# Cumulated decays of an SSM layer scanned as rows and laid over the partitions by DMA, with GpSimd's pooling sums between the two halves

## What was changed

- VectorE makes the cumulated decays with a scan over 16 rows of 128 tokens, twice, in place of TensorE's triangular products.
- GpSimd's DMA queue stores these rows to DRAM and loads them back laid over all 128 partitions, 1 MB for each half, into `r_all` and `lnrow`. Two loads of layer-norm rows into `lnrow` (`ln_rows("ln0")`) move behind the last reader of these values.
- TensorE's 32 spreading products and three small products are dropped.
- For the first half the mask is added in place, four heads at a time, with no wait for the exponentials; the second half keeps the `seg` buffer and its waits.
- GpSimd's pooling sums wait in addition until `lmat` of the first half is finished (`lmat_ready` 2).

```diff
+        acs_rows = nc.dram_tensor("acs_rows", (HEADS, S), F32, kind="Internal").ap()
+        acs_all = (r_all[:, :].rearrange("p (h s) -> p h s", h=HEADS),
+                   lnrow[:, :, :].rearrange("p a (b s) -> p (a b) s", s=P))
...
             pool.dma_start(pool_w_sb[:, :, :], A["pool_w"][0].rearrange("g c d -> c g d")).then_inc(sem("poolw_landed"), 16)
-            ln_rows("ln0")
+            pool.wait_ge(sem("acs_ready"), 2)
+            pool.dma_start(acs_rows[:, :], small[0:16, 3, :]).then_inc(sem("poolw_landed"), 16)
+            pool.wait_ge(sem("poolw_landed"), 32)
+            for j in range(2):
+                pool.dma_start(acs_all[j], acs_rows[:, j * P:(j + 1) * P].rearrange("(o h) s -> o h s", o=1)
+                               .to_broadcast([P, HEADS, P])).then_inc(sem("acs_landed"), 16)
             pool.wait_ge(sem("pad_zero"), 3)
             pool.wait_ge(sem("even_evac"), 8)
+            pool.wait_ge(sem("lmat_ready"), 2)
             src = u_pad
...
+            pool.wait_ge(sem("seg_done"), 8)
+            pool.wait_ge(sem("eacs_done"), 4)
+            ln_rows("ln0")
...
             def even_head(j):
                 if j == 0:
-
-                    pe.wait_ge(sem("tok_ready"), 1)
-                    pe.wait_ge(sem("fixed"), 1)
-                    for c in range(2):
-                        pe.matmul(PS[:, 0, 64 + 16 * c:80 + 16 * c], triu, tok[:, c, 16:32], start=True, stop=True)
-                    pe.matmul(PS[:, 0, 96:112], ones[:, :], tok[:, 0, 16:32], start=True, stop=True)\
-                        .then_inc(sem("acs_done"), 1)
...
-            def even_bcast(j):
...
-                for h in range(HEADS):
-                    last = pe.matmul(PS[:, h // 4, (h % 4) * P:(h % 4) * P + P],
-                                     tok[:, j, 16 + h:17 + h].to_broadcast([P, P]), triu, start=True, stop=True)
-                    if h % 4 == 3:
-                        last.then_inc(sem("acs_bcast"), 1)
...
-                        last = act.activation(lmat[:, h, :], seg[:, (h % 4) * P:(h % 4) * P + P], ACT.Exp,
+                        last = act.activation(lmat[:, h, :], seg[:, (h % 4) * P:(h % 4) * P + P] if j else acs_all[0][:, h, :], ACT.Exp,
                                               bias=neg_acs[:, j, h:h + 1])
...
                         if q == 0:
+                            act.wait_ge(sem("acs_landed"), 32)
                             act.wait_ge(sem("pool_diff"), 4)
-                        act.activation(e_acs[:, 4 * q:4 * q + 4, :], PS[:, q, :].rearrange("p (h s) -> p h s", h=4), ACT.Exp)\
+                        act.activation(e_acs[:, 4 * q:4 * q + 4, :], acs_all[1][:, 4 * q:4 * q + 4, :], ACT.Exp)\
                            .then_inc(sem("eacs_done"), 1)
...
+            for j in range(2):
+                cols = slice(j * P, (j + 1) * P)
+                dve.tensor_tensor_scan(small[0:16, 3, cols], small[0:16, 1, cols], small[0:16, 1, cols], 0.0, ALU.add, ALU.bypass)\
+                   .then_inc(sem("acs_ready"), 1)
...
             def even_bcast(j):
                 for q in range(4):
-                    dve.wait_ge(sem("acs_bcast"), 4 * j + q + 1)
-                    if 4 * j + q:
-                        dve.wait_ge(sem("exp_done"), 4 * j + q)
-                    dve.tensor_tensor(seg.rearrange("p (h s) -> p h s", h=4), PS[:, q, :].rearrange("p (h s) -> p h s", h=4),
+                    dve.wait_ge(sem("acs_landed"), 32)
+                    if j and q:
+                        dve.wait_ge(sem("exp_done"), 4 + q)
+                    four = acs_all[j][:, 4 * q:4 * q + 4, :]
+                    dve.tensor_tensor(seg.rearrange("p (h s) -> p h s", h=4) if j else four, four,
                                       cst("ssm_mask").rearrange("p (o s) -> p o s", o=1).to_broadcast([P, 4, P]), ALU.add)\
                        .then_inc(sem("seg_done"), 1)
```

More of the change, by code:

```diff
@@ L774, in even_small @@
             def even_small(_):
-                pe.wait_ge(sem("da_ready"), 1)
+                pe.wait_ge(sem("acs_ready"), 2)
                 for j in range(2):
@@ L779, in even_small @@
                         o = 32 * j + 16 * q
-                        last = pe.transpose(PS[:, 0, o:o + 16], small[0:16, q, j * P:(j + 1) * P], ident[0:16, 0:16])
+                        last = pe.transpose(PS[:, 0, o:o + 16], small[0:16, 3 * q, j * P:(j + 1) * P], ident[0:16, 0:16])
                 last.then_inc(sem("tok_turned"), 1)
@@ L794, in even_head @@
                 if j == 0:
-                    pe.wait_ge(sem("tok_ready"), 1)
-                    pe.wait_ge(sem("fixed"), 1)
-                    for c in range(2):
-                        pe.matmul(PS[:, 0, 64 + 16 * c:80 + 16 * c], triu, tok[:, c, 16:32], start=True, stop=True)
-                    pe.matmul(PS[:, 0, 96:112], ones[:, :], tok[:, 0, 16:32], start=True, stop=True)\
-                        .then_inc(sem("acs_done"), 1)
-                if j == 0:
                     pe.wait_ge(sem("xbc_ready"), 6)
@@ L856, in even_pool @@
                     pe.wait_ge(sem("pool_diff"), 4)
-                    pe.wait_ge(sem("poolw_landed"), 16)
+                    pe.wait_ge(sem("poolw_landed"), 32)
                 else:
@@ L864, in even_pool @@
                 if i == 1:
-                    pe.wait_ge(sem("seg_done"), 8)
-                    pe.wait_ge(sem("eacs_done"), 4)
+                    pe.wait_ge(sem("tok_ready"), 1)
+                    pe.wait_ge(sem("b_tok_ready"), 1)
+                    pe.wait_ge(sem("cb_ready"), 1)
                     pe.wait_ge(sem("pool_lo_ready"), 1)
@@ L870, in _ @@
             for step, arg in EVEN_STEPS:
-                {"proj": even_proj, "small": even_small, "head": even_head, "bcast": even_bcast, "state": even_state,
+                {"proj": even_proj, "small": even_small, "head": even_head, "bcast": lambda _: None, "state": even_state,
                  "y": even_y, "pool": even_pool}[step](arg)
@@ L1301, in even_head @@
                 if j == 0:
-                    act.wait_ge(sem("acs_ready"), 2)
+                    act.wait_ge(sem("acs_ready"), 4)
                     act.activation(decay[:, 1, :], decay[:, 0, :], ACT.Exp).then_inc(sem("decay_ready"), 1)
@@ L1790, in _ @@
                .then_inc(sem("da_ready"), 1)
+            dve.wait_ge(sem("da_ready"), 1)
+            for j in range(2):
+                cols = slice(j * P, (j + 1) * P)
+                dve.tensor_tensor_scan(small[0:16, 3, cols], small[0:16, 1, cols], small[0:16, 1, cols], 0.0, ALU.add, ALU.bypass)\
+                   .then_inc(sem("acs_ready"), 1)
             dve.wait_ge(sem("vecs_ready"), 1)
@@ L1823, in even_head @@
                 if j == 0:
[L1824 to L1828, removed]
-                    dve.wait_ge(sem("tok_ready"), 1)
+                    dve.wait_ge(sem("tok_ready"), 1)
+                    dve.tensor_scalar(neg_acs[:, :, :], tok[:, :, 16:32], -1.0, None, ALU.mult).then_inc(sem("acs_ready"), 1)
+                    dve.wait_ge(sem("acs_ready"), 3)
+                    dve.wait_ge(sem("acs_landed"), 32)
+                    dve.tensor_tensor(decay[:, 0, :], neg_acs[:, 0, :], acs_all[0][:, :, P - 1], ALU.add)\
+                       .then_inc(sem("acs_ready"), 1)
                 dve.wait_ge(sem("xtok_done"), j + 1)
```

## What the kernel has to compute

```python
dt = jax.nn.softplus(dt.astype(F32) + dt_bias)
a = -jnp.exp(a_log.astype(F32))
xdt = xh * dtc[..., None]
da = dtc * a.reshape(G, E)
acs = jnp.cumsum(da, axis=2).transpose(0, 1, 3, 4, 2)      # within each half of 128 tokens
seg = acs[..., :, None] - acs[..., None, :]
lmat = jnp.exp(jnp.where(tri, seg, -jnp.inf))              # 128 x 128 for each of 16 heads and 2 halves
y_diag = jnp.einsum('bclgn,bcsgn->bcgls', cc, bc) ... lmat ... xdt
decay_states = jnp.exp(acs[..., -1:] - acs)
y_off = jnp.einsum('bclgn,bcgepn,bcgel->bclgep', cc, prev, jnp.exp(acs))
# beside it: multiscale_pool(u): running means over 2, 4, 8, 16 tokens, minus u, then a 128x128 product per group
```

## The kernel as it stood

| what | us |
|---|---|
| time, median of 3 runs (lowest, highest) | 980.95 (979.12, 981.13) |
| the profiled execution: its own time | 980.15 |
| the profiled execution: its span | 978.3 |
| busy: PE, PEld | 944.3, 862.8 |
| busy: DVE, ACT, POOL | 645.9, 466.6, 62.0 |
| share of the chain that ended last: PE, DVE, ACT, issue | 80%, 10%, 5%, 3% |

### Its profile

The page is one execution under the profiler, slowest core; times in us unless marked ns, Lnnn a source line. Parts: engine busy times, 40 slices in busy tenths (PEclk is TensorE's granted clock), DMA queues, the critical chain, the costliest instruction groups (busy, mean ns, idle before and its releaser), DMA issues.

```text
span 978.3 us, 15123 instructions
## 1 busy us (share of the span) xinstructions
PE 944.3 (97%) x6537; PEld 862.8 (88%) x6537; DVE 645.9 (66%) x737; ACT 466.6 (48%) x577; POOL 62.0 (6%) x79
## 2 busy tenths in 40 slices
PE   6999989999999999999899999999899999999997
PEld 6999879999999799876699989998799989999986
DVE  4976896645454863676659788788866865555554
ACT  6556744434343465755544343445344644444442
POOL 2034000000000000220030001000000000000000
PEclk9999999999999999999999999999999999999999
DMA  9744466565565453412579999995566456566531
GB/s 280 239 131 130 136 205 219 186 195 178 181 203 177 130 173 110 133 44 87 176 283 331 381 317 338 308 348 165 185 198 198 130 175 213 175 194 191 174 128 44
DMA packets 122282, 190.52 MB, mean 195 GB/s; under 512 B 6566, under 2 KB 103080, under 8 KB 119144
## 3 DMA queue, kind: packets, MB, share of 16 engines
q1 hardware_dynamic: 115184, 156.94, 49.5%
q0 software_dynamic: 5616, 31.78, 8.8%
q10 hardware_dynamic: 1416, 0.83, 0.3%
HBM read 188.49 MB, written 1.05 MB: 194 GB/s over the span
## 4 chain that ended last, share of the span: by engine, by line
PE 80%; DVE 10%; ACT 5%; issue 3%; DMA 1%; DVEq 0%; POOL 0%; ACTq 0%
PE PS L565 15%; PE PS L567 15%; PE PS L566 15%; PE PS L572 10%; PE PS L574 9%; PE PS L573 9%; DVE lo L1575 3%; ACT hi L1136 2%; PE PS L699 1%; PE PS L663 1%; DMA raw<-even_w_in 1%; DVE r L1645 1%; ACT hid L1437 1%; DMA sq<-norm_gains 1%; ACT sq L1321 1%
## 5 line engine op out<-in xcount | busy, mean ns | idle before, releaser
L1575 DVE TENSOR_TENSOR lo<-raw,hi 128x2048 fp32r<-128x2048 f32 (+2 forms) x150 | 336.1, 2258 | 168.8 <-ACT hi L1136 168.6
L565 PE MATMUL PS<-x_hi,hi 128*128 128x256 f32 x1320 | 374.4, 284 | 1.9 <-DVE x_lo L1772 1.9
L567 PE MATMUL PS<-x_hi,lo 128*128 128x256 f32 x1320 | 372.3, 282 | 0.0
L566 PE MATMUL PS<-x_lo,hi 128*128 128x256 f32 x1320 | 371.7, 282 | 0.0
L1136 ACT ACTIVATE hi<-raw 128x2048 fp32r<-128x2048 f32 (+2 forms) x150 | 278.1, 1880 | 10.2 <-DMA raw<-even_w_in 8.0
L565 PEld LDWEIGHTS PS<-x_hi,hi 128*128 128x128 f32 x1320 | 251.2, 190 | 4.3 <-DVE lo L1575 2.3
L566 PEld LDWEIGHTS PS<-x_lo,hi 128*128 128x128 f32 x1320 | 251.2, 190 | 1.9 <-issue 0.5
L567 PEld LDWEIGHTS PS<-x_hi,lo 128*128 128x128 f32 x1320 | 251.2, 190 | 0.0
L572 PE MATMUL PS<-hi,hid_hi 128*128 128x512 f32 x352 | 141.2, 401 | 1.1 <-DVE lo L1575 0.7
L574 PE MATMUL PS<-hi,hid_lo 128*128 128x512 f32 x352 | 138.6, 394 | 0.0
L573 PE MATMUL PS<-lo,hid_hi 128*128 128x512 f32 x352 | 138.5, 393 | 0.0
(11 more groups left out here) (280 smaller groups left out, 825.5 us busy)
## 6 DMA issues: line engine op xcount, KB each, us to landing
raw<-ffn_w_gate SPq DMA_DIRECT2D x22, 1024.0 KB, 5.4
raw<-ffn_w_up SPq DMA_DIRECT2D x22, 1024.0 KB, 5.5
raw<-ffn_w_down SPq DMA_DIRECT2D x22, 1024.0 KB, 5.0
raw<-mlp_w_in SPq DMA_DIRECT2D x16, 1024.0 KB, 5.6
raw<-mlp_w_out SPq DMA_DIRECT2D x16, 1024.0 KB, 5.0
sq<-ada_w POOLq DMA_DIRECT2D x12, 1024.0 KB, 6.3
r<-ada_w POOLq DMA_DIRECT2D x12, 1024.0 KB, 7.2
raw<-sc_w_in SPq DMA_DIRECT2D x12, 1024.0 KB, 5.3
```

The lines of the kernel that those rows point to most:

```text
L565: pe.matmul(dst, wh, hi, start=start, stop=False, skip_group_check=True)
L566: pe.matmul(dst, wh, lo, start=False, stop=False, skip_group_check=True)
L567: return pe.matmul(dst, wl, hi, start=False, stop=stop_, skip_group_check=True)
L1575: dve.tensor_tensor(split_view("lo", c), split_view("raw", c), split_view("hi", c).bitcast(F32), ALU.subtract)\
```

## A guess before measuring

TensorE was taken to set the pace up to 90 us, the VectorE and ScalarE chain from 90 to 130. A gain near 1.9 us, some given back to the clock, left 980.95 less 1.6: 979.3 us, range 976.6 to 981.8.

## Timing with the edit

New time over old: 1.0024, so close to no change.

| kernel | median us (lowest, highest), runs | ratio to the kernel before, 95% interval |
|---|---|---|
| before | 980.95 (979.12, 983.26), 19 | |
| changed | 983.03 (981.18, 986.31), 19 | 1.0024 [1.0014, 1.0033] |

The change makes the kernel slower by 0.24% by the ratio; the medians lie 2.1 us apart. The profiled execution of the changed kernel took 982.19 us with a span of 980.4 us. In the changed kernel's profile it gets there 1.1 us later than in that of the kernel before (ScalarE's eviction behind it starts at 28.19 and 27.07 us).

The account below looks back on a forecast made before the run.

Parts of the forecast that it names:

- the step that failed: The two broadcasts, issued near 30 us, should land well before they are wanted at 61 us; no cost was counted.
- the forecast 72.7: First half's lmat ready near 72.7 us: mask starts at 65.8, then sixteen exponentials and the last product.
- The sums behind the first half: GpSimd's sums wait for lmat, take 19 us, end near 92 us; TensorE idles from 86, ScalarE's store comes about 92.
- transposes about 4 us earlier: TensorE's transposes, ending at 90.2 us, end near 86 without the first half's spreading (3.57 us) and small products.
- The clock: TensorE leaving the idle stretch at a lower clock may give back some of the chain's 1.9 us gain.
- The gain itself: With the remaining quarters running a little closer, the chain behind the pooling products gains near 1.9 us.
- The way to slower: GpSimd locked out more, ending near 95 us; ScalarE's chain 2 us later, 982.8 us; slower by over 0.2%: chance 0.20.

## Afterwards

### Why the prediction was wrong

The forecast was 979.3 us, a gain of 1.6 us; measured were 983.03 us, a loss of 2.1 us by the medians and of 0.24% by the ratio, 1.0024 [1.0014, 1.0033].

**Main cause, and the step that failed.** The forecast let the two broadcasts of 1 MB (GpSimd's loads that lay the cumulated decays over all partitions), issued near 30 us, cost nothing, since they would land well before they are wanted at 61 us. They did land by 43 us. But the forecast asked only when their own data was wanted, and not what they would hold up: a weight chunk that was loading beside them took 11.1 us to land in place of 6.7, ScalarE waited 4.28 us for it, VectorE's low part of it began at 47.06 us in place of 44.49, and the first half's masks at 68.36 us in place of 65.79. With only the second broadcast held back to about 52 us, the chunk took 7.4 us, the wait shrank to 0.51 us and the ratio to the kernel before was 1.0000 [0.9992, 1.0009]. With the same bytes at the same place, but in pieces of 8 KB and not of 512 bytes, the chunk took 8.5 us, the wait was 1.63 us and the ratio 0.9996 [0.9985, 1.0007]. TensorE's start differs from execution to execution, ahead of any part of the change, but that is not the cause: it was as late as in the changed kernel's profile, or later, in both of these executions, and the masks began at 66.28 and 66.35 us. Each of these edits leaves the products, masks and sums where they are and takes back the whole loss, so it is shown that the broadcasts in short pieces, beside the weight loads, make the difference between slower and no change. The windows from 33 to 45 us show DMA engines that are full either way, at 312 GB/s with short pieces and 360 GB/s with long ones; from 24 to 46 us the same bytes of GpSimd's queue took 36.7% of the engines' time in short pieces and 27.1% in long ones. The page "DMA: Bandwidth & Descriptors" of the Trainium skill, section "Queues, rings and completion order", says that each DMA engine takes turns between the queues that have work; by that rule a second full queue slows the weights, and the traces agree: the chunk took 5.7 and 6.7 us with no broadcast beside it, 7.4 and 8.8 us with one, 8.5 us with both in long pieces, and 11.1 to 12.0 us with both in short pieces. The same page's section "Why small descriptors are slow (HBM only)" has a fixed overhead for each packet; the fall from 360 to 312 GB/s is in its direction (656 packets of GpSimd's queue with short pieces, 400 with long ones), though no run here shows the overhead itself.

**Why the delay was not hidden.** With the same traffic in the kernel before, where TensorE keeps its products, the chunk was as late (ScalarE waited 4.78 us) and the mask began 3.4 us later, yet the ratio was 1.0006 [0.9994, 1.0017], not clearly a loss; about 0.75 us of the delay reached TensorE in its trace. In the changed kernel the loss shows at GpSimd's pooling sums: they wait for the first half's masked exponentials (`lmat`), which came at 75.1 us in place of the forecast 72.7. That is not its only way: with the sums freed of that wait the kernel took 982.44 us (1.0014), and holding the second broadcast back as well still took 2.4 us off. That the relief of TensorE made this chain the critical one is argued from the traces; the interval of the run with the traffic alone leaves up to 1.7 us open.

**The sums behind the first half.** The forecast had GpSimd's sums, which now wait for the first half, last 19 us, end near 92 us, hold TensorE from 86 to 92 us, and ScalarE's first store of exponentials to about 92. They began 2.6 us later than forecast, lasted 19.5 us and ended at 94.8; TensorE stood still 7.06 us. With the second broadcast held back they ended at 92.0 and let ScalarE store at 92.06 us: the mechanism and its size were right, and its start was moved by the collision. The forecast of transposes about 4 us earlier holds too: counted from the end of TensorE's third projection, a mark ahead of the change, they came 3.4 us earlier in the changed kernel, and 4.2 us in the two runs with the second broadcast late or in long pieces. One line put into the kernel before, that made the sums wait in the same way, cost 0.11%, with an interval from 0.00 to 0.22.

**The clock.** The forecast let the lower clock after the idle stretch give back about 0.3 us of 1.9. It was mis-sized, by what the traces show. The granted clock fell to 0.50 while TensorE idled, and from the first pooling product to the third it took 9.04 us in place of 6.92. With the second broadcast held back ScalarE was 1.26 us ahead of the kernel before at its first store, and VectorE's gating of the SSM output behind it only 0.14 us: 1.1 us of the gain is lost between the two, and the lower clock is what the trace shows there. No run changed the clock alone, so this is argued: it would be why taking the collision away brings the time back to that of the kernel before and not to the forecast gain.

**The gain itself.** Products of 3.57 us ahead of 90 us were to bring a gain of 1.9 us in the chain. With both edits together, the sums early and the second broadcast late, the gain was 0.14% [0.05, 0.22], about 1.4 us. Two things in the trace stand against more: the early sums stretch the in-place masks from 2.49 to 6.86 us, and TensorE waits 2.3 us for ScalarE behind them; and ScalarE and VectorE go through the second half's quarters in turn as before, so that TensorE waits 3.89 us for them at the third pooling product. Neither was tested by itself.

**The way to slower.** The forecast's other side put the end of the sums near 95 us and the time at 982.8 us (2 us on 980.95 would be 982.95), through a GpSimd locked out for longer. The sums did end at 94.8 us, but they were hardly longer (19.5 us); they began late. That its numbers came out is luck: its reason was not what happened.

### What to carry to other kernels

A transfer that lands long before its own reader can still be on the critical path through what it shares the DMA engines with: compare its bytes and pieces with the weight stream in that stretch, not only its landing with its use. When data is to be laid over all partitions, store it so that each partition reads one long piece; that was worth 0.28% here by the two ratios, at the cost of an access pattern. And work taken off TensorE ahead of a chain of other engines is worth only what that chain moves, less what TensorE then loses by standing still.

### What was not expected of the hardware

- VectorE and GpSimd slow each other in both directions. Four masks with two SBUF operands took 2.49 us alone and 6.86 us beside GpSimd's sums; with one operand in PSUM they took 0.68 to 0.69 us each beside the same sums. The other way, a subtraction of GpSimd took 2.71 us beside a low part of VectorE and 0.74 us elsewhere in the kernel before. The page "SBUF — State Buffer" of the Trainium skill, section "SBUF: two separate sides", says that the two engines share a pair of ports, that one of them holds for a whole instruction, and that an operation of VectorE with two SBUF inputs contends for it with an operation of GpSimd that reads SBUF; the numbers of this case agree.
- The granted clock of TensorE went to 0.50 in an idle stretch of 7 us and stayed there for 5 us of full work after it. An idle stretch of 4.88 us did the same: the pooling products behind it took 2.04 us in place of 1.02.
- Short pieces cost their neighbour as much as themselves: the two broadcasts took 2.3 and 3.2 us longer to land than with long pieces, still well ahead of their use, and the weight chunk beside them 2.6 us longer, which is what the kernel paid for.
